# Scaling the selected-branch probabilities on ScalarE, and two remainders in another order

### What does this kernel compute?

```python
h = rmsnorm(x, norm1_g); proj = h @ w_in         # q, k and v of three branches, gates, pooling, merge
# three attentions per head: compressed blocks, selected blocks, window of 512
p = softmax(where(mask, q @ k.T * scale - slope * dist, NEG))
o = g_cmp * (p_cmp @ v_cmp) + g_slc * (p_slc @ v_slc) + g_win * (p_win @ v_win)
a = o @ w_attn_proj; b = pool_mixer(u_pool) @ w_pool_proj
x = x + (merge0 * a + merge1 * b) @ w_out
h = rmsnorm(x, norm2_g); x = x + square(relu(h @ w_ff1)) @ w_ff2
return rmsnorm(x, final_g)
```

### What does the change do?

The eight scalings of the selected branch leave VectorE; ScalarE makes each right behind the window and compressed exponentials of the same head. In the first group they stand in the loop behind `y_hi`, the rounded pooling product. Independently, in VectorE's program the fourth remainder of FIRST_UPS moves ahead of the remainders of the second half of x1.

```diff
@@ ScalarE
+            def slc_scaled(h):
+
+                act.wait_ge(weight_step, 4 * (h // GR) + 2)
+                row = prob[:, h % GR, 0:S]
+                nc.scalar.activation(row, row, ACT.Copy, scale=weight[:, h, SLC:SLC + 1]).then_inc(slc_ready, 1)
+
...
                 win_exponentials(r)
                 if r == 1:
                     gates_tanh(0)
+                slc_scaled(r)
...
             win_exponentials(4)
+            slc_scaled(4)
             win_exponentials(5)
+            slc_scaled(5)
             win_exponentials(6)
+            slc_scaled(6)
             gates_tanh(2)
             win_exponentials(7)
+            slc_scaled(7)
@@ VectorE
             win_masked(0)
             slc_weights(0)
-            for r in range(GR):
-                scaled(r, SLC, 0, S, slc_ready)
-                if r + 1 < GR:
-                    win_masked(r + 1)
+            for r in range(1, GR):
+                win_masked(r)
...
             win_masked(4)
-            scaled(4, SLC, 0, S, slc_ready)
             out_sum(0)
             win_masked(5)
-            scaled(5, SLC, 0, S, slc_ready)
             los(panel(PM + 3)[1:2])
             win_masked(6)
-            scaled(6, SLC, 0, S, slc_ready)
             win_masked(7)
-            scaled(7, SLC, 0, S, slc_ready)
...
             residual(1)
-            los(FIRST_UPS[2:3])
+            los(FIRST_UPS[2:4])
             residual_lo(1)
-            los(FIRST_UPS[3:])
+            los(FIRST_UPS[4:])
```

### What does the profiler show before the change?

How to read it: one execution, slowest core, us unless ns; L and a number is a source line. 1 busy time by engine, 2 the same in 40 slices (tenths; PEclk the granted TensorE clock), 3 DMA queues, 4 the chain that set the end, 5 groups by cost and what they waited for, 6 DMA issues and landing times.

```text
span 330.0 us, 4147 instructions; the slowest of 8 cores (320.9 to 330.0 us)
## 1 busy us (share of the span) xinstructions
PE 298.0 (90%) x1498; PEld 244.5 (74%) x1498; DVE 248.5 (75%) x355; ACT 198.2 (60%) x304; POOL 60.3 (18%) x36
## 2 busy tenths in 40 slices
PE   8699999989999966999869389999899999999992
PEld 8578978889999844876648176777678888888871
DVE  0599547964554899697977954896799898898884
ACT  2798222452536718489655367578197697678642
POOL 0002000000000199183914963000000000000000
PEclk9799879999999997899978769999799999999999
DMA  7999900185305999800585003999999999999501
GB/s 119 337 331 322 304 3 1 35 254 142 114 0 154 286 293 332 336 3 3 143 279 151 0 0 69 280 337 300 302 248 326 301 299 346 322 365 307 215 1 64
DMA packets 19828, 66.20 MB, mean 201 GB/s; under 512 B 2592, under 2 KB 2784, under 8 KB 19680
## 3 DMA queue, kind: packets, MB, share of 16 engines
q1 hardware_dynamic: 19808, 65.93, 63.8%
HBM read 65.40 MB, written 0.52 MB: 200 GB/s over the span
## 4 chain that ended last, share of the span: by engine, by line
PE 63%; DVE 24%; ACT 6%; issue 3%; DMA 3%; SPq 0%; ACTq 0%; DVEq 0%
PE ps L1140 16%; PE ps L1141 15%; PE ps L1142 15%; DVE prob L894 8%; PE ps L1372 4%; DVE w_lo L356 4%; DMA x_raw<-x_t 3%; DVE cmp_in L805 2%; PE ps L1243 2%; DVE prob L849 2%; PE ps L1312 2%; ACT w_hi L524 2%; PE ps L1161 1%; PE ps L1384 1%; PE ps L1231 1%
## 5 line engine op out<-in xcount | busy, mean ns | idle before, releaser
L524 ACT ACTIVATE w_hi<-w_raw 128x1024 fp32r<-128x1024 f32 x104 | 102.9, 1053 | 4.3 <-PE ps L1142 4.2
L356 DVE TENSOR_TENSOR w_lo<-w_raw,w_hi 128x1024 fp32r<-128x1024 f32 x84 | 98.4, 1221 | 0.4 <-ACT w_hi L524 0.3
L356 POOL TENSOR_TENSOR w_lo<-w_raw,w_hi 128x1024 fp32r<-128x1024 f32 x20 | 49.5, 2504 | 28.3 <-ACT w_hi L524 28.3
L894 DVE TENSOR_SCALAR prob<-prob,weight 128x1024 f32<-128x1024 f32 (+2 forms) x24 | 32.5, 1382 | 0.0
L524 ACT ACTIVATE pth<-ps 128x512 fp32r<-128x512 f32 (+1 forms) x28 | 16.7, 596 | 20.3 <-PE ps L1372 20.1
L1140 PE MATMUL ps<-w_hi,x1Th 128*128 128x512 f32 x64 | 26.7, 417 | 2.1 <-DVE w_lo L356 2.1
L932 DVE TENSOR_TENSOR ptl<-ps,pth 128x512 fp32r<-128x512 f32 (+1 forms) x28 | 19.0, 685 | 11.7 <-ACT pth L524 11.4
L1142 PE MATMUL ps<-w_hi,x1Tl 128*128 128x512 f32 x64 | 26.1, 407 | 0.0
L1141 PE MATMUL ps<-w_lo,x1Th 128*128 128x512 f32 x64 | 26.0, 406 | 0.0
L1372 PE MATMUL ps<-ident_sb,prob 128*128 128x128 f32 (+1 forms) x112 | 20.0, 313 | 6.5 <-DVE prob L894 6.5
L1140 PE MATMUL ps<-w_hi,hTh 128*128 128x512 f32 x64 | 25.5, 399 | 0.3 <-DVE hTl L1098 0.3
(11 more groups left out here) (202 smaller groups left out, 647.4 us busy)
## 6 DMA issues: line engine op xcount, KB each, us to landing
w_raw<-w_panels SPq DMA_DIRECT2D x104, 512.0 KB, 13.6
x_raw<-x_t SPq DMA_DIRECT2D x7, 512.0 KB, 10.5
w_v_raw<-w_v SPq DMA_DIRECT2D x4, 280.0 KB, 11.8
w_ka_raw<-w_k SPq DMA_DIRECT2D x4, 256.0 KB, 10.0
w_kb_raw<-w_k SPq DMA_DIRECT2D x4, 256.0 KB, 14.8
w<-w SPq DMA_DIRECT2D x1, 1024.0 KB, 6.6
mask_sb<-mask SPq DMA_DIRECT2D x1, 608.0 KB, 12.3
x_raw<-x_t SPq DMA_DIRECT2D x2, 256.0 KB, 7.6
```

The lines of the kernel that those rows point to most:

```text
L356: eng.tensor_tensor(lo_of(n)[:, j], raw_of(n)[:, j], hi_of(n)[:, j].bitcast(F32), ALU.subtract).then_inc(lo_done[lo_engine(n, j)], 1)
L524: return nc.scalar.activation(dst, src, ACT.Copy)
L894: dve.tensor_scalar(row, row, weight[:, h, branch:branch + 1], None, ALU.mult).then_inc(done, 1)
```

### How long did it take before?

| what | value |
|---|---|
| median of 3 runs | 329.85 us (329.81 to 330.14) |
| the profiled execution's own time | 331.75 us |
| its span on the slowest core, core 5 | 330.0 us |
| TensorE busy | 298.0 us (90%) |
| VectorE busy | 248.5 us (75%) |
| ScalarE busy | 198.2 us (60%) |
| GpSimd busy | 60.3 us (18%) |
| scalings of probabilities on VectorE (line 894) | 24, 32.5 us |

### Did it help?

Slower: a run takes 1.1% more time than it did.

The kernel became slower: 333.74 us (median of 6 runs) beside 330.0 us for the kernel before on the same chip, a ratio of 1.011 with a 95% interval of 1.0077 to 1.0142. By the ratio that is about 3.6 us more, outside the predicted range.

The account below looks back on a forecast made before the run. The prediction took a relay to bound the kernel: VectorE masks, ScalarE exponentiates, TensorE transposes once a group's four selected rows are scaled. Its terms, +3.5 - 1.2 - 2.2 = +0.1 us, gave 329.8 us likeliest, range 328.0 to 331.8.

Parts of the forecast that it names:

- First group: First group's window exponentials on ScalarE: four scalings, 0.97 us each, enter a gapless run; last scaled row about +3.5 us later.
- less contention on GpSimd: Pooling chain on GpSimd: may lose some contention with VectorE, 0.3 us.
- Second group: Second group: without VectorE's 2.97 us scalings maxima come early, ScalarE runs back to back, transposes start about 1.2 us earlier.
- the forecast 9.3: Second group on ScalarE: exponentials, scalings and tanh of four heads back to back from 159.4, ending near 168.7.
- Clock after idle time: First group, slow side: TensorE's longer idle time costs it clock as well, and the time is 331.3 us.
- Remainders: First-up products: TensorE's 2.12 us wait shrinks to about 0.85, -1.3 us; with some clock gain, -2.2 us taken.
- the lower clock behind it: First-up products behind TensorE's stall: matmuls 0.43 us apart instead of 0.24; up to 1.5 us more gain if avoided.

### Why was the prediction wrong?

**The main cause.** The change puts four scalings of 128x1024 between ScalarE's window exponentials of the first group. That is a stretch in which ScalarE has no gap, from the rounded pooling product to the copies of transposed rows, and TensorE waits for its end. The stretch grew from 7.42 to 11.63 us on the median core. With the whole change, but these four passes placed ahead of the wait for the pooling product, where ScalarE had been idle, the stretch was 6.16 us and the kernel took 335.44 us where the kernel before took 340.6 on that chip (0.9837); the whole change as made took 333.74 where the kernel before took 330.0 (1.011). With the swap of the remainders alone the kernel took 337.62 us on that chip; with the first group's scalings on ScalarE on top of the swap it took 342.97, with the second group's on top of the swap 340.36. Of these +5.35 and +2.7 us, 3.4 and 2.3 stand in the stages of the group that was moved.

**First group: foreseen.** The prediction said that the four passes lengthen ScalarE's gapless stretch by 3.5 us, less perhaps 0.3 us for less contention on GpSimd. The traces show +4.21 and -0.79, together +3.4. Both terms were undersized, and it is luck that they nearly cancel. A pass between exponentials holds ScalarE for 1.04 us, not the 0.97 of four weight copies in a row: on core 5, from which the 3.5 was read, the transposes start 3.77 us later behind yh. The rest of the 4.21 lies between the start of the transposes and the first copy, and in the median over the cores. The pooling chain on GpSimd, beside which VectorE made its scalings before, gained 0.79.

**Second group: the step that failed.** The prediction said that without VectorE's scalings of 2.97 us the row maxima come early, ScalarE works back to back, and the transposes start 1.2 us earlier. They start 0.80 us later, counted from ScalarE's copy ahead of the group's first exponentials, on every core. ScalarE was not back to back: it stood idle for 1.63 us behind the shift of the second head, which kept VectorE for 1.84 us, though it is 128x2, while GpSimd was in its passes of 2.4 us. The wait did not go away with the large scalings; the next small instruction of the same kind took it over. In the kernel before, the shift of the same head took 0.42 us. A scaling took 1.16 us on average where 0.97 was put in. Four heads at 1.15 + 1.16, the tanh at 0.58 and the idle 1.63 make 11.45 us, the measured time from 162.16 to 173.61 on core 0, in place of the forecast 9.3 (whose own terms, four times 1.15 + 0.97 and 0.6, add up to 9.1).

That agrees with the Trainium skill, "SBUF — State Buffer", section "Who interferes with whom": a tensor_scalar on VectorE in a two-port mode and GpSimd shut each other out for the whole instruction. Here the same instruction took 1.84 us beside GpSimd's passes and 0.17 after they had ended, on all eight cores within 0.02 us. No run moved GpSimd's passes or the shift, so that the one holds up the other rests on this timing alone.

**Clock after idle time: left out of the sum.** The prediction named it only for the first group and only as the way to 331.3 us. There it cost little, +0.41 us behind the first copy at most, since TensorE had been idle for about 3 us and slow afterwards in the kernel before too. It came in the second group: TensorE idle for 5.04 us in place of 0.16, eight transposes at 1.97 us in place of 1.75, the products behind them 0.43 us apart in place of 0.23, and +1.84 us on the median core. When TensorE was given 18 small products to make in its idle time, the stage took 26.66 us in place of 28.78, and the kernel 330.93 us on a chip where the kernel before took 331.33 (1.0006). The Trainium skill, "TensorE: Matmul & The Clock Gate", section "What's actually happening", has the clock at 1.2 GHz after idle time and 2.4 GHz when busy; the trace agrees, with a granted clock of 0.50 behind the idle time and 0.99 later, and 0.43 and 0.23 us for the same product.

**Remainders: right mechanism, oversized.** The prediction took -2.2 us, 1.3 from the stall and the rest from the lower clock behind it. On the median core it was -1.41 (6.83 to 5.42), the stall of 2.12 us having become 0.71, where 0.85 was forecast. The clock part was read from one core that had it; only three cores did, all of one die (4, 5 and 7), and on the other five there was nothing to win.

**The sum.** Forecast: +3.5 - 1.2 - 2.2 = +0.1. Measured by stages: +3.4 + 0.4 + 0.8 + 1.8 - 1.4 = +5.0 us, and +4.5 us in the median span. The time is that of the slowest core and grew by 3.6 us, less than the median span, since before the slowest core had lost clock that the others kept. On cores 2 and 3 of the profile after, ScalarE also waited for weight transfers in the feed-forward part, up to 2.36 us at a time, and from the first relu to the end they took 93.6 us where the median cores took 91.5; the cause was not followed up.

### What carries over to other kernels?

Before work is moved to a less busy engine, look for where in its program it will stand: an engine that is 60% busy on average can be without a gap just where the others wait for it, and the same passes a few instructions earlier, in its idle time, turned a loss of 1.1% into a gain of 1.6% (each against the kernel before on its own chip). When a long instruction that waits for a neighbouring engine is removed, count on the next small one to wait in its place. What both remedies give together, the first group's passes ahead of the wait and TensorE kept busy in the second, was not tried. Price the clock that an engine loses through a longer wait, and read such prices from several cores, since one core's trace can carry a loss that the others don't have.

### What did the runs show of the hardware?

- An instruction of 256 elements on VectorE (tensor_scalar, 128x2) takes 0.17 us alone and up to 1.86 us while GpSimd runs passes of 128x1024 of 2.4 us each.
- A wait of 5.0 us, in place of 0.1 to 1.0 us, ahead of a burst cost TensorE 1.8 us behind it; 18 small products, 4.18 us of work into a bank that was overwritten anyway, gave all of it back, and the stage then agreed on all eight cores within 0.03 us.
- A scaling pass of 128x1024 on ScalarE stands in the timeline with 1.14 us. The next instruction started 1.04 us after it in the first group and 1.14 to 1.19 us after it in the second; what makes the difference was not tested.
- The same kernel took 330.0 us on one chip and 340.6 on another, where the mean granted clock was 0.90 in place of 0.96. In the dense feed-forward products, from 240 to 310 us, all eight cores of the first chip were granted 1.00, and those of the second 0.83 to 0.92 (with the swap alone).
